# The router's logits computed with the weights stationary, in two halves of TensorE's array

## The chip, the cores and the metric

The kernel runs on one core of one Trainium2 chip. The metric is the device time of one execution in microseconds (us). Everything is fp32; a matrix product in fp32 shows as two passes in the trace (a weight load and a matmul each). A measurement is a median of several executions, and the profile is one execution recorded by itself.

## The reference, cut to what matters

One step of a decoder layer for a prompt of 1024 tokens and 8 decode tokens: a combined input projection, sliding-window attention and a Mamba-2 scan side by side, an output projection with a residual, and a mixture of 32 experts. The change is in the routing:

```python
h  = x + concat(attn, ssm) @ w_out
t  = rms_norm(h, norm2)
g_prob   = softmax(t @ w_grp + b_grp)               # 4 expert groups, top 1
e_logits = (t @ w_exp + b_exp).reshape(-1, 4, 8)    # 32 experts, those of the chosen group
e_top, e_idx = top_k(softmax(e_logits[chosen group]), 2)
```

So each token needs 4 + 32 = 36 logits over 1024 channels. The rest of the routing decides which slot of which expert a token takes, and the experts start from that table.

## The kernel before, in words

Each engine has its own program, written out by hand in the order in which it runs; engines wait for each other on semaphores. `now(engine, name, i)` waits until step `name` of item i is done, `last` until that of item i - 1 is. The kernel has three stages: a loop over 8 tiles of 128 tokens (projection, attention, scan), the stage of the output projection and the routing (392 to about 541 us of the span), and the 32 experts.

The middle stage goes through nine *places*: tiles 0 to 5, the 8 decode tokens (place 6), tiles 6 and 7 (places 7 and 8). `ORDER` lists them. For one place the steps are:

- TensorE, `pe_out` (L1774): the output projection, 8 k blocks for each of two column halves, 16 passes of 512 columns a half.
- VectorE, `dve_residual` (L957): adds the rows of x, a half at a time; both done is `hres`.
- TensorE, `pe_turn_t` (L1797): turns h into channels by tokens, into PSUM banks 5 and 6; waits for `hres`.
- ScalarE, `act_residual`: stores h and sums its squares; GpSimd, `pool_h`: the reciprocal root; VectorE, `dve_norm2` (L972): the normed rows t; ScalarE, `act_store_t`: stores them for the experts' gathers.
- ScalarE, `act_turned_t` (L696): copies the turned h out of banks 5 and 6 to `tT`; it stands behind `act_store_t` in ScalarE's order.
- TensorE, `pe_router` (L1802): 8 products, `tT` (128 tokens wide) stationary, `w_route` (36 columns) moving, summed in bank 7. The step's semaphore is `lgm`.
- VectorE, `dve_router` (L986): scales by the reciprocal root, adds the bias, finds the group and the two experts; ScalarE, `act_router`: the exponentials; TensorE, `pe_rank` (L1809), and VectorE, `dve_rank`: the slot numbers.

These steps are interleaved. While TensorE projects tile i + 1, the routing of tile i runs; on VectorE the second residual of tile i + 1 comes behind the routing of tile i, in program order. Into the same order the mixing of the decode tokens is laid: eight decode states, one for each decode token (`act_state`, then `dve_state`, then `pool_state`), from place 2 to place 4, with a gate and a mean over channels after the eighth (`dve_state_gate`, TensorE's `pe_state_mean`). On ScalarE states 6 and 7 come behind `act_turned_t` of place 4. On TensorE place 4 has the projection of tile 5: first half, router, turned prompt state, half of the second half, the state's mean, the rest, the ranks of place 4, the turn of tile 5.

The last place has nothing to hide behind: turn, copies (half by ScalarE, half by VectorE), router, `dve_router`, ranks, the matmuls that build the slot table (`pe_choices`), then GpSimd's gathers and the experts.

Of the kernel before, what the change touches and what calls it, by code (L numbers as in the profile page):

```python
# [68 lines left out]
C_DEAL = C_SLOT + 3  # L69
C_END = C_DEAL + P  # L70
RUNS = ROWS // 4
# [33 lines left out]
def shape_constants():  # L105

    c = np.zeros((P, C_END), np.float32)
    r, q = np.arange(P)[:, None], np.arange(P)[None, :]
    c[:, C_ID:C_ID + P] = r == q
    c[:, C_TRI:C_TRI + P] = r <= q  # L110
    c[:, C_STRICT:C_STRICT + P] = r < q
    c[:, C_ONES:C_ONES + P] = 1.0
    c[:, C_BAND:C_BAND + P] = np.where(q > r, 0.0, -BIG)
    c[:, C_BAND + P:C_BAND + 2 * P] = np.where(q <= r, 0.0, -BIG)
    c[:, C_IOTA:C_IOTA + NE] = np.arange(NE)
    i = np.arange(2 * TILES)
    c[:, C_CHOICE:C_CHOICE + 2 * TILES] = i // 2 * P + r - EMPTY
    c[0:ROWS, C_SLOT] = EMPTY
    c[ROWS:P, C_SLOT] = SEQ + np.arange(DEC)
    c[:, C_RANK:C_RANK + 2] = 2 * SEQ + r  # L120
    slot = np.arange(ROWS)
    c[:, C_DEAL:C_DEAL + ROWS] = slot % 4 * RUNS + slot // 4
    c[:, C_DEAL + ROWS:C_DEAL + P] = 2 * SEQ + np.arange(DEC)
    return c
# [11 lines left out]
def layer_kernel(nc, I, O):  # L136
    with ExitStack() as ctx:
# [20 lines left out]
        w_route = sb("w_route", [P, KC, NG + NE])  # L158
        b_route = sb("b_route", [P, NG + NE])
        par = sb("par", [P, PAR_END])  # L160
        norm1, norm2_chan, conv_w, conv_b, dt_bias, a_neg, d_skip, ssm_norm, qk_norm, sink = (par[:, at:at + n] for at, n in PAR_AT)
# [149 lines left out]
        for name in ("ssq xs xm xT tapa tapc projq projk projz proja projc qe qkv vc rawa dtp dl dta z rawc cumm cum ecd qsq qs qkr qkt qkc "  # L311
                     "se smax pexp prob ptm pta ptb pv at convd xcs xtm xtk xdt xde xd rmin rexpd cbm md ydm yf "
                     "stm std ysq ys yg ytm gt conva woa wob hra hres hsq hs td ttm tt lgm sel gex rsel rankm rankd").split():
            S[name] = sem("s_" + name)
# [5 lines left out]
        E_ = {}  # L320
        for name in ("turn xa xd up sil hid dn ready ya yd dec idx free").split():
            E_[name] = sem("e_" + name)
# [379 lines left out]
        def act_conv(act, tile):  # L702
            now(act, "convd", tile)
            last(act, "ydm", tile)
            act.activation(xc[:, :, :], cv[:, :, :], ACT.Silu).then_inc(S["xcs"], 1)

        def act_router(act, tile, n):
            now(act, "sel", tile)
            act.activation(rexp[0:n, :], lg[0:n, 0:NG], ACT.Exp, bias=rt[0:n, 0:1], accum_out=rt[0:n, 1:2])
            act.activation(rt[0:n, 3:4], e8[0:n, 1:2], ACT.Exp, bias=rt[0:n, 2:3]).then_inc(S["gex"], 1)  # L710

        @block.scalar
        def _(act):
            credit(act, "ssq tapa tapc qe qkv vc dl z rawa rawc ecd pexp pta at xcs xtk rexpd ysq hsq tt gex")
            act.sem_inc(mix_out, 16)
# [89 lines left out]
            act.wait_ge(T["cv"], 1)  # L805
            act.activation(st_xc[:, :, :], st_acc[:, :, :], ACT.Silu).then_inc(T["cv"], 1)
            act_router(act, 0, P)
            act_residual(act, 1)
            act_store_t(act, 1)

            act_turned_t(act, 1, P)
            act_scores()
            act_router(act, 1, P)
            act_residual(act, 2)
# [3 lines left out]
            act.wait_ge(T["xz"], 1)  # L818
            act_state(0)
            act_state(1)  # L820
            act_router(act, 2, P)
# [4 lines left out]
            act_state(2)  # L826
            act_state(3)
            act_state(4)
            act_router(act, 3, P)
# [4 lines left out]
            act_turned_t(act, 4, P)  # L834
            act_state(6)
            act_state(7)
            act_router(act, 4, P)
# [3 lines left out]
            act_turned_t(act, 5, P)  # L841
            act_residual(act, 6)
            act_turned_t(act, 6, DEC)
            act_router(act, 5, P)
            act_store_t(act, 6)
            act_router(act, 6, DEC)
            act_residual(act, 7)
            act_store_t(act, 7)

            act_turned_t(act, 7, P)  # L850
            act_router(act, 7, P)
            act_square(act, 8)
            act_turned_half(act, 8)
            act_store_h(act, 8)
            act_store_t(act, 8)
            act_router(act, 8, P)

# [186 lines left out]
        def _(dve):  # L1044
# [9 lines left out]
            dve.memset(mask[:, 0, :], -BIG)  # L1054
            dve.memset(lg[:, :], -BIG)
            dve.drain().then_inc(T["init"], 1)
            dve.wait_ge(first_in, 48)
# [479 lines left out]
        def _(pool):  # L1537
# [134 lines left out]
            pool.wait_ge(t_out, 16 * (TILES + 1))  # L1672
            pool.sem_inc(E_["ready"], 1)
            pool.wait_ge(T["slots"], 2)
# [122 lines left out]
        def pe_turn_t(pe, tile, n):  # L1797
            now(pe, "hres", tile)
            last(pe, "tt", tile)
            pe_turn_x(pe, back(tile)[0:n, :], ident[0:n, 0:n], n, (5, 6), S["ttm"])  # L1800

        def pe_router(pe, tile, n):  # L1802
            now(pe, "tt", tile)
            last(pe, "rankd", ranked(tile))
            for k in range(KC):
                ins = pe.matmul(bank[7][0:n, 0:NG + NE], tT[:, k, 0:n], w_route[:, k, :], start=k == 0, stop=k == KC - 1)  # L1806
            ins.then_inc(S["lgm"], 1)

# [6 lines left out]
        def _(pe):  # L1815
            pe.sem_inc(scored, 4)
            credit(pe, "xm projq projk projz proja projc cumm qkt ptm pv xtm ydm stm ytm woa wob ttm lgm rankm")
            pe.wait_ge(first_in, 48)
# [193 lines left out]
            def pe_routed(i):  # L2012
                pe_router(pe, i, width(ORDER[i]))

            def pe_ranked(i):
                pe_rank(pe, i, width(ORDER[i]))
# [9 lines left out]
            pe_routed(0)  # L2026
            pe_out(pe, 1, 1, rear)
            pe_head_scales()
# [7 lines left out]
            pe_rows_bc()  # L2036
            pe_out(pe, 2, 1)
            pe_ranked(1)
# [4 lines left out]
            pe_probs_turned()  # L2043
            pe_out(pe, 3, 1)
            pe_ranked(2)
# [3 lines left out]
            pe_routed(3)  # L2049
            pe_out(pe, 4, 1, front)  # L2050
            pe_values()
# [6 lines left out]
            pe_final_state()  # L2058
            pe_out(pe, 5, 1, front)
            pe_state_mean()  # L2060
# [4 lines left out]
            for k in range(KC):  # L2065
                pe_out_decode(pe, k)
                pe_out(pe, 6, 0, (k,))
            pe_routed(5)
            pe_turned(6)
            pe_out(pe, 6, 1, front)  # L2070
            pe_ranked(5)
            pe_out(pe, 6, 1, range(KC // 2, KC - 2))
            pe_routed(6)
            pe_out(pe, 6, 1, range(KC - 2, KC))

            pe_out(pe, 7, 0, front)
# [3 lines left out]
            pe.wait_ge(T["part"], 1)  # L2080
            pe_choices(range(0, half), early, pairs, stop=False)
            pe_out(pe, 7, 1, front)
            pe.wait_ge(T["part"], 3)
# [7 lines left out]
            pe.wait_ge(T["part"], 4)  # L2091
            pe_choices(range(EARLY - 4, EARLY - 2), early, pairs, start=False, stop=False)
            pe_ranked(8)
            pe.wait_ge(T["part"], 5)
# [97 lines left out]
```

## Time and profile before

| what | value |
|---|---|
| median of 3 runs | 762.32 us (760.96 to 762.87) |
| profiled execution, its own time | 761.4 us |
| its span, first to last instruction | 759.5 us |
| mean granted TensorE clock | 0.984 |
| TensorE busy | 725.7 us (96%) |
| VectorE busy | 495.3 us (65%) |
| ScalarE busy | 273.0 us (36%) |
| GpSimd busy | 248.5 us (33%) |

In the rows PE is TensorE, PEld its weight loads, DVE VectorE, ACT ScalarE, POOL GpSimd, and ACTq an issue of ScalarE's DMA queue; L1806 is line 1806 of the kernel. Times are in us from the start of the span. A row of the table of stretches gives start and end, length, then the busy time (instructions) of PE, PEld, DVE, ACT and POOL, the granted clock as a share of 2.4 GHz, the DMA engines' busy share and GB/s. A row of a list in order of time gives start, length, engine, line, operation, output and inputs, shapes; it may stand for several instructions of one kind (x16); its second number is the time from the start of the first to the end of the last, tail included, so rows overlap by that tail. In brackets is the idle time of the engine before the row and what ended it.

### The profile page before, as it was taken

To read this page: it belongs to the slowest core of one execution; us is meant where nothing else is said; L and a number is where in the kernel's file an instruction comes from. 1 tells how busy PE (TensorE), PEld (TensorE's weight loads), DVE (VectorE), ACT (ScalarE), POOL (GpSimd) and SP (SyncE) were. 2 spreads that over 40 slices of the span, in tenths; PEclk is the share of its full clock that TensorE was granted. 3 is DMA by queue.
4 is the path that set the end of the run, shared out by engine and by line. 5 is a ranking of instruction groups with operands and counts; after the bars stand their busy time and mean duration, and the time that the engine had idled before them with its cause. 6 is when DMAs were issued, how large, how long until landed. Compare 5 with 4: busy or idle time off the path is not lost.

```text
span 759.5 us, 13073 instructions
## 1 busy us (share of the span) xinstructions
PE 725.7 (96%) x4340; PEld 530.0 (70%) x4340; DVE 495.3 (65%) x1217; ACT 273.0 (36%) x653; POOL 248.5 (33%) x301
## 2 busy tenths in 40 slices
PE   4999999999999999999999999999499999999995
PEld 2958678785867778585655555356488888888884
DVE  2578979797896979799674467555524444444443
ACT  1355453544535354543543343111122222222221
POOL 0244233333423333342210023200334444444432
PEclk9999999999999999999999999999599999999998
DMA  9910301102030290104169677731369999999943
GB/s 303 391 37 1 114 1 62 52 26 89 0 112 0 81 285 8 55 0 115 62 194 294 246 292 253 252 117 44 115 206 345 340 343 335 339 346 336 349 94 40
DMA packets 58876, 126.74 MB, mean 167 GB/s; under 512 B 15940, under 2 KB 28260, under 8 KB 58684
## 3 DMA queue, kind: packets, MB, share of 16 engines
q1 hardware_dynamic: 47284, 99.94, 38.3%
q0 software_dynamic: 9216, 17.85, 9.9%
q10 hardware_dynamic: 2336, 8.46, 2.8%
q8 instruction: 20, 0.33, 0.2%
q14 instruction: 20, 0.16, 0.1%
HBM read 109.88 MB, written 33.16 MB: 188 GB/s over the span
## 4 chain that ended last, share of the span: by engine, by line
PE 53%; issue 16%; DVE 15%; POOL 5%; DVEq 4%; POOLq 3%; ACT 2%; DMA 1%; ACTq 0%
PE bank L2108 15%; PE bank L1782 10%; PE bank L2114 8%; DVE cv L1078 6%; PE bank L1715 5%; PE bank L1764 3%; PE bank L1724 3%; POOL rstd L1534 2%; POOLq L1577 2%; POOLq L1533 1%; DVEq L935 1%; DVEq L1076 1%; PE bank L1806 1%; POOL cv L1578 1%; DVE w_arena L1283 1%
## 5 line engine op out<-in xcount | busy, mean ns | idle before, releaser
L2108 PEld LDWEIGHTS bank<-w_arena 128*128 128x128 f32 x992 | 117.7, 195 | 15.6 <-issue 14.3
L2108 PE MATMUL bank<-w_arena 128*128 128x128 f32 x992 | 118.0, 278 | 0.9 <-ACT w_arena L865 0.9
L1782 PE MATMUL bank<-w_out_sb,mix_back 128*128 128x512 f32 x256 | 116.8, 600 | 0.0
L1782 PEld LDWEIGHTS bank<-w_out_sb,mix_back 128*128 128x128 f32 x256 | 46.3, 190 | 50.2 <-issue 50.0
L1724 PE MATMUL bank<-w_arena,tT 128*128 128x512 f32 (+1 forms) x192 | 73.1, 535 | 2.5 <-DMA w_arena<-in_w_in 2.5
L1472 DVE TENSOR_TENSOR w_arena<-w_arena,bank 128x128 f32<-128x128 f32 x32 | 9.2, 288 | 98.0 <-ACT w_arena L870 98.0
L1724 PE MATMUL bank<-w_arena,xT 128*128 128x512 f32 (+1 forms) x192 | 71.6, 526 | 0.0
L1078 DVE SCALAR_TENSOR_TENSOR cv<-raw,par,cv 128x128 f32<-128x128 f32 x192 | 68.9, 420 | 2.4
L1532 POOL TENSOR_TENSOR stat<-stat,eps 128x1 f32<-128x1 f32 (+4 forms) x35 | 9.6, 273 | 163.0 <-ACT junk L675 89.4
L2114 PE MATMUL bank<-w_arena 128*128 128x512 f32 x124 | 60.8, 613 | 0.7 <-DVE w_arena L1472 0.7
L1724 PEld LDWEIGHTS bank<-w_arena,tT 128*128 128x128 f32 x192 | 36.3, 194 | 33.9 <-issue 32.1
L1764 PEld LDWEIGHTS bank<-xT,w_arena 128*128 128x128 f32 x512 | 58.4, 192 | 0.5
L1764 PEld LDWEIGHTS bank<-tT,w_arena 128*128 128x128 f32 x512 | 58.2, 192 | 0.5 <-ACT qk L633 0.2
L1764 PE MATMUL bank<-xT,w_arena 128*128 128x128 f32 x512 | 58.5, 275 | 0.0
L1644 POOL DMA_INDIRECT out_y_prompt<-w_out_sb,idx_out x32 | 51.4, 1607 | 21.1 <-POOL idx_in L1631 12.4
L1764 PE MATMUL bank<-tT,w_arena 128*128 128x128 f32 x512 | 58.3, 275 | 0.0
L1724 PEld LDWEIGHTS bank<-w_arena,xT 128*128 128x128 f32 x192 | 35.6, 190 | 29.9 <-issue 28.1
L870 ACT ACTIVATE w_arena<-bank 128x128 f32<-128x128 f32 x32 | 8.9, 277 | 92.4 <-PE bank L2108 92.4
L1467 DVE TENSOR_TENSOR w_out_sb<-w_out_sb 32x1024 f32<-32x1024 f32 x32 | 39.1, 1222 | 1.1
L741 ACT ACTIVATE s<-s,top 128x256 f32<-128x256 f32 x64 | 31.6, 494 | 22.1 <-DVE top L1124 22.1
L1534 POOL TENSOR_TENSOR rstd<-stat,neg_half 128x1 f32<-128x1 f32 (+4 forms) x35 | 35.4, 1012 | 5.3 <-issue 0.4
L878 ACT ACTIVATE w_out_sb<-bank,gate_col 128x512 f32<-128x512 f32 x32 | 22.0, 687 | 41.6 <-PE bank L2114 33.4
(316 smaller groups left out, 1205.2 us busy)
## 6 DMA issues: line engine op xcount, KB each, us to landing
w_arena<-in_w_gate SPq DMA_DIRECT2D x31, 512.0 KB, 5.3
w_arena<-in_w_up SPq DMA_DIRECT2D x31, 512.0 KB, 6.3
w_arena<-in_w_down SPq DMA_DIRECT2D x31, 512.0 KB, 9.5
x<-in_x_prompt SPq DMA_DIRECT2D x16, 512.0 KB, 5.4
w_arena<-in_w_in SPq DMA_DIRECT2D x3, 2048.0 KB, 14.2
mix_back<-in_x_prompt_by_channel SPq DMA_DIRECT2D x8, 512.0 KB, 4.0
cum_rows<-cum_dram SPq DMA_DIRECT2D x8, 512.0 KB, 4.4
mix_dram<-mix SPq DMA_DIRECT2D x8, 512.0 KB, 5.2
```

The lines of the kernel that those rows point to most:

```text
L741: act.activation(s[:, hh, :], s[:, hh, :], ACT.Exp, bias=top[:, 1, hh:hh + 1], accum_out=top[:, 2, hh:hh + 1])
L878: act.activation(yo[w][:, 0:512], bank[6][:, :], ACT.Copy, scale=gate_col[w][:, 0:1]).then_inc(E_["ya"], 1)
L1078: dve.scalar_tensor_tensor(out=cv[:, c, :], in0=raw[:, c, k:k + P], scalar=conv_w[:, c, k:k + 1], in1=cv[:, c, :], op0=ALU.mult, op1=ALU.add)
L1467: dve.tensor_tensor(decoded[DEC_AT:P, :], decoded[DEC_AT:P, :], yo[w][DEC_AT:P, :], ALU.add).then_inc(E_["dec"], 1)
L1534: pool.tensor_tensor(rstd[0:n, col:col + count], stat[0:n, col:col + count], neg_half[0:n, 0:count], ALU.pow).then_inc(S[done], 1)
L1644: pool.indirect_dma_start(y_prompt, bass.IndirectOffsetOnAxis(ap=idx_out[w][:, :].bitcast(U32), axis=0), out, None, bounds_check=SEQ - 1, ...
L1715: ins = pe.transpose(bank[banks[k // 4]][:, (k % 4) * n:(k % 4 + 1) * n], cols, ids)
L1724: ins = pe.matmul(out, xT[u][:, k, 0:n], w_in[:, k, cols], start=k == 0, stop=k == KC - 1)
L1764: ins = pe.matmul(bank[half][:, c * P:(c + 1) * P], w_in[:, k, at:at + P], xT[u][:, k, :], start=k == 0, stop=k == KC - 1)
L1782: ins = pe.matmul(bank[out_bank(i, c)][:, :], mix_back[tile % 2][:, k, :], w_out[:, k, 512 * c:512 * c + 512], start=k == 0, stop=k == KC - 1)
L2108: ins = pe.matmul(out[:, a * P:(a + 1) * P], gu[:, a, k, :], xgT[w % 2][:, k, :], start=k == 0, stop=k == KC - 1)
L2114: ins = pe.matmul(bank[6 + c][:, :], hidT[w % 2], down[:, 512 * c:512 * c + 512], start=True, stop=True)
```

## The change

The router's operands change places. The 36 columns of `w_route` are stationary and the tokens move; k blocks 0 to 3 go to columns 0 to 35 of the array and k blocks 4 to 7 to columns 64 to 99, so that bank 5 gets two partial sums of the logits, by expert and token, at partitions 0 to 35 and 64 to 99. ScalarE copies both to a new tile `lgT` (`act_logits`, a new step `lgc`), which was cleared at the start. One more product (`pe_logits`) has `lgT` stationary over 100 partitions and a constant moving that has a one where the partition modulo 64 is the column: it turns the logits back to tokens by experts, adds the two parts, and writes them to bank 7 as before. `lgm` is now the end of that product. On TensorE `pe_logged(i)` mostly stands two k blocks of the projection behind the router; on ScalarE `act_logits` stands at a place of its own in the order. A semaphore that nothing waited for goes.

The diff, without the lists of semaphore names (`lgt` and `lgc` are added to them):

```diff
 C_DEAL = C_SLOT + 3
-C_END = C_DEAL + P
+C_PICK = C_DEAL + P
+C_END = C_PICK + NG + NE
 RUNS = ROWS // 4
...
     c[:, C_RANK:C_RANK + 2] = 2 * SEQ + r
+    c[:, C_PICK:C_END] = r % HD == np.arange(NG + NE)[None, :]
     slot = np.arange(ROWS)
...
         b_route = sb("b_route", [P, NG + NE])
+        lgT = sb("lgT", [P, P])
         par = sb("par", [P, PAR_END])
...
         E_ = {}
-        for name in ("turn xa xd up sil hid dn ready ya yd dec idx free").split():
+        for name in ("turn xa xd up sil hid dn ya yd dec idx free").split():
             E_[name] = sem("e_" + name)
...
 
+        def act_logits(act, tile, n):
+
+            now(act, "lgt", tile)
+            last(act, "lgm", tile)
+            for at in (0, HD):
+                ins = act.activation(lgT[at:at + NG + NE, 0:n], bank[5][at:at + NG + NE, 0:n], ACT.Copy)
+            ins.then_inc(S["lgc"], 1)
+
         def act_router(act, tile, n):
...
             act.activation(st_xc[:, :, :], st_acc[:, :, :], ACT.Silu).then_inc(T["cv"], 1)
+            act_logits(act, 0, P)
             act_router(act, 0, P)
...
             act_scores()
+            act_logits(act, 1, P)
             act_router(act, 1, P)
...
             act_state(0)
+            act_logits(act, 2, P)
             act_state(1)
...
             act_state(3)
+            act_logits(act, 3, P)
             act_state(4)
...
             act_state(6)
+            act_logits(act, 4, P)
             act_state(7)
...
             act_residual(act, 6)
+            act_logits(act, 5, P)
             act_turned_t(act, 6, DEC)
...
             act_store_t(act, 6)
+            act_logits(act, 6, DEC)
             act_router(act, 6, DEC)
...
             act_turned_t(act, 7, P)
+            act_logits(act, 7, P)
             act_router(act, 7, P)
...
             act_store_t(act, 8)
+            act_logits(act, 8, P)
             act_router(act, 8, P)
...
             dve.memset(lg[:, :], -BIG)
+            dve.memset(lgT[:, :], 0.0)
             dve.drain().then_inc(T["init"], 1)
...
             pool.wait_ge(t_out, 16 * (TILES + 1))
-            pool.sem_inc(E_["ready"], 1)
             pool.wait_ge(T["slots"], 2)
...
             now(pe, "hres", tile)
-            last(pe, "tt", tile)
+            last(pe, "tt lgc", tile)
             pe_turn_x(pe, back(tile)[0:n, :], ident[0:n, 0:n], n, (5, 6), S["ttm"])
...
             now(pe, "tt", tile)
+            for k in range(KC // 2):
+                for part in range(2):
+                    ins = pe.matmul(bank[5][part * HD:part * HD + NG + NE, 0:n], w_route[:, part * KC // 2 + k, :], tT[:, part * KC // 2 + k, 0:n],
+                                    start=k == 0, stop=k == KC // 2 - 1)
+            ins.then_inc(S["lgt"], 1)
+
+        def pe_logits(pe, tile, n):
+
+            now(pe, "lgc", tile)
             last(pe, "rankd", ranked(tile))
-            for k in range(KC):
-                ins = pe.matmul(bank[7][0:n, 0:NG + NE], tT[:, k, 0:n], w_route[:, k, :], start=k == 0, stop=k == KC - 1)
-            ins.then_inc(S["lgm"], 1)
+            both_parts = HD + NG + NE
+            pe.matmul(bank[7][0:n, 0:NG + NE], lgT[0:both_parts, 0:n], con[0:both_parts, C_PICK:C_END], start=True, stop=True).then_inc(S["lgm"], 1)
 
...
 
+            def pe_logged(i):
+                pe_logits(pe, i, width(ORDER[i]))
+
             def pe_ranked(i):
...
             pe_routed(0)
-            pe_out(pe, 1, 1, rear)
+            pe_out(pe, 1, 1, rear[:2])
+            pe_logged(0)
+            pe_out(pe, 1, 1, rear[2:])
             pe_head_scales()
...
             pe_rows_bc()
-            pe_out(pe, 2, 1)
+            pe_out(pe, 2, 1, range(0, 2))
+            pe_logged(1)
+            pe_out(pe, 2, 1, range(2, KC))
             pe_ranked(1)
...
             pe_probs_turned()
-            pe_out(pe, 3, 1)
+            pe_out(pe, 3, 1, range(0, 2))
+            pe_logged(2)
+            pe_out(pe, 3, 1, range(2, KC))
             pe_ranked(2)
...
             pe_routed(3)
-            pe_out(pe, 4, 1, front)
+            pe_out(pe, 4, 1, range(0, 2))
+            pe_logged(3)
+            pe_out(pe, 4, 1, range(2, KC // 2))
             pe_values()
...
             pe_final_state()
-            pe_out(pe, 5, 1, front)
+            pe_out(pe, 5, 1, range(0, 2))
+            pe_logged(4)
+            pe_out(pe, 5, 1, range(2, KC // 2))
             pe_state_mean()
...
             pe_routed(5)
+            pe_out(pe, 6, 1, range(0, 2))
+            pe_logged(5)
             pe_turned(6)
-            pe_out(pe, 6, 1, front)
+            pe_out(pe, 6, 1, range(2, KC // 2))
             pe_ranked(5)
...
             pe_out(pe, 6, 1, range(KC - 2, KC))
+            pe_logged(6)
 
...
             pe_choices(range(0, half), early, pairs, stop=False)
+            pe_logged(7)
             pe_out(pe, 7, 1, front)
...
             pe_choices(range(EARLY - 4, EARLY - 2), early, pairs, start=False, stop=False)
+            pe_logged(8)
             pe_ranked(8)
```

## Rows read from the trace of the kernel before

**Rows 1.** the table of stretches, its columns as told above.

```profile
392.00:529.00 137.00, 134.62 (x605) 75.04 (x604) 77.85 (x296) 36.32 (x107) 20.37 (x34) 1.00 0.64 224
529.00:534.00 5.00, 3.80 (x30) 3.50 (x29) 4.48 (x15) 1.75 (x3) 0.73 (x2) 0.94 0.28 110
534.00:546.00 12.00, 2.96 (x12) 2.50 (x12) 8.25 (x43) 0.57 (x3) 3.00 (x7) 0.50 0.23 80
```

**Rows 2.** TensorE in order of time: prices, and places 0 to 4.

```profile
401.01 1.87 PE L1806 MATMUL bank<-w_route,tT 128*128 128x36 f32 x16
402.71 3.68 PE L1782 MATMUL bank<-w_out_sb,mix_back 128*128 128x512 f32 x8
...
408.02 1.12 PE L1715 MATMUL bank<-con,x 128*128 128x128 f32 x8
...
453.88 1.87 PE L1806 MATMUL bank<-w_route,tT 128*128 128x36 f32 x16
...
478.74 0.30 PE L1989 MATMUL bank<-st_g,con 128*128 128x32 f32 x2
478.88 3.68 PE L1782 MATMUL bank<-w_out_sb,mix_back 128*128 128x512 f32 x8
```

**Rows 3.** the same list, passes in three column groups, and what follows them.

```profile
362.80 1.92 PE L1738 MATMUL bank<-w_arena,tT 128*8 128x128 f32 x48
364.65 0.71 PE L1865 MATMUL bank<-xc 128*128 128x128 f32 x4
```

**Rows 4.** VectorE in order of time: logits and residuals, places 0 to 3.

```profile
402.92 0.22 DVE L992 SCALAR_TENSOR_TENSOR lg<-bank,rstd,b_route 128x4 f32<-128x4 f32 x1 [4.37 <-PE bank L1806]
...
406.43 0.69 DVE L965 TENSOR_TENSOR x<-x,bank 128x512 f32<-128x512 f32 x1
...
419.80 0.22 DVE L992 SCALAR_TENSOR_TENSOR lg<-bank,rstd,b_route 128x4 f32<-128x4 f32 x1 [1.02 <-PE bank L1806]
...
427.10 0.69 DVE L965 TENSOR_TENSOR x<-x,bank 128x512 f32<-128x512 f32 x1 [1.28 <-PE bank L1782]
...
437.62 0.22 DVE L992 SCALAR_TENSOR_TENSOR lg<-bank,rstd,b_route 128x4 f32<-128x4 f32 x1 [1.02 <-PE bank L1806]
...
445.27 0.69 DVE L965 TENSOR_TENSOR x<-x,bank 128x512 f32<-128x512 f32 x1 [0.46 <-PE bank L1782]
...
457.02 0.21 DVE L992 SCALAR_TENSOR_TENSOR lg<-bank,rstd,b_route 128x4 f32<-128x4 f32 x1
```

**Rows 5.** ScalarE in order of time: decode states 6 and 7 at place 4.

```profile
470.48 2.44 ACT L787 ACTIVATE cv<-w_arena,st_dx 128x128 f32<-128x128 f32 x8
```

**Rows 6.** VectorE in order of time: decode state 7, and the residual of tile 5.

```profile
473.44 1.70 DVE L1283 SCALAR_TENSOR_TENSOR w_arena<-w_arena,st_sc,cv 128x128 f32<-128x128 f32 x4
...
483.58 0.68 DVE L965 TENSOR_TENSOR x<-x,bank 128x512 f32<-128x512 f32 x1
```

**Rows 7.** TensorE in order of time: router of place 4, turn of tile 5, router of place 7.

```profile
473.13 1.87 PE L1806 MATMUL bank<-w_route,tT 128*128 128x36 f32 x16
...
484.32 1.16 PE L1715 MATMUL bank<-con,x 128*128 128x128 f32 x8 [0.98 <-DVE x L965]
...
516.90 1.87 PE L1806 MATMUL bank<-w_route,tT 128*128 128x36 f32 x16
```

**Rows 8.** VectorE in order of time: logits and a residual at places 5 to 8.

```profile
500.06 0.22 DVE L992 SCALAR_TENSOR_TENSOR lg<-bank,rstd,b_route 128x4 f32<-128x4 f32 x1 [0.33 <-PE bank L1806]
...
507.44 0.21 DVE L992 SCALAR_TENSOR_TENSOR lg<-bank,rstd,b_route 8x4 f32<-8x4 f32 x1 [1.22 <-PE bank L1806]
...
510.56 0.69 DVE L965 TENSOR_TENSOR x<-x,bank 128x512 f32<-128x512 f32 x1
...
533.58 0.22 DVE L992 SCALAR_TENSOR_TENSOR lg<-bank,rstd,b_route 128x4 f32<-128x4 f32 x1
```

**Rows 9.** ScalarE in order of time: the last full turn's end, the last store.

```profile
516.09 0.59 ACT L700 ACTIVATE tT<-bank 128x512 f32<-128x512 f32 x1
...
533.69 0.33 ACTq L694 DMA_DIRECT2D t_dram<-t  x1
```

More of the change, by code:

```diff
@@ L312, in layer_kernel @@
                      "se smax pexp prob ptm pta ptb pv at convd xcs xtm xtk xdt xde xd rmin rexpd cbm md ydm yf "
-                     "stm std ysq ys yg ytm gt conva woa wob hra hres hsq hs td ttm tt lgm sel gex rsel rankm rankd").split():
+                     "stm std ysq ys yg ytm gt conva woa wob hra hres hsq hs td ttm tt lgt lgc lgm sel gex rsel rankm rankd").split():
             S[name] = sem("s_" + name)
@@ L713, in _ @@
         def _(act):
-            credit(act, "ssq tapa tapc qe qkv vc dl z rawa rawc ecd pexp pta at xcs xtk rexpd ysq hsq tt gex")
+            credit(act, "ssq tapa tapc qe qkv vc dl z rawa rawc ecd pexp pta at xcs xtk rexpd ysq hsq tt lgc gex")
             act.sem_inc(mix_out, 16)
@@ L1816, in _ @@
             pe.sem_inc(scored, 4)
-            credit(pe, "xm projq projk projz proja projc cumm qkt ptm pv xtm ydm stm ytm woa wob ttm lgm rankm")
+            credit(pe, "xm projq projk projz proja projc cumm qkt ptm pv xtm ydm stm ytm woa wob ttm lgt lgm rankm")
             pe.wait_ge(first_in, 48)
```

## The prediction, on record before the result was known

> **What bounds the kernel now.** I read the busy table by stages first. Routing lies in the stage of the output projection, 392 to 529 us: TensorE is busy in 134.62 of 137.00 us, VectorE in 77.85 [rows 1]. The reader is to see a stage that looks bound by TensorE, so that a shorter router looks like time won. Then I read TensorE's list in order of time for prices [rows 2, 3], and last the lists of VectorE and ScalarE [rows 4 to 9], because the change puts a round trip TensorE, ScalarE, TensorE in front of the logits that VectorE waits for. There the reader is to see how little room there is: VectorE stood idle before the router's result at places 0, 1 and 2 (4.37, 1.02, 1.02 us), and then had only 0, 1.28 and 0.46 us of idle time before the second residual of the next tile [rows 4]. TensorE's next turn waits for that residual. So what the rows say is that logits which come later delay TensorE, almost at once.
>
> **The change, part by part.**
>
> *The router on TensorE.* Before, 16 passes took 402.71 - 401.01 = 1.70 us [rows 2], 0.106 each. After, there are again 16 passes, now with 128 moving columns and 36 stationary ones, but two at a time. The nearest row is 48 passes in three column groups, most of 128 moving columns: 364.65 - 362.80 = 1.85 us, which is 16 slots of 0.107 and 0.14 over [rows 3]. So 8 slots and 0.14: 1.0 us. The ends: 0.85 with nothing lost, 1.84 if the halves do not overlap. The Trainium skill (TensorEngine Tiling (Array Packing), Key Properties) says that a change of the tiling mode drains the engine; the trace agrees as far as these 0.14 us go, and without them each logit would come 0.14 us sooner and the sum below would be some 0.7 us less.
>
> *The adding matmul.* Nearest row: a single fp32 product of 32 columns (two passes) keeps the next work off for 478.88 - 478.74 = 0.14 us, and its result is there after 0.30 [rows 2]. I take 0.2 of TensorE (ends 0.14 and 0.6, twice the 0.30, at half clock) and 0.35 until VectorE starts. TensorE's own gain for one tile is then 1.70 - 1.0 - 0.2 = 0.5 us.
>
> *The copies on ScalarE.* Two of 36x128. ScalarE's 128x128 activations run at 2.44 / 8 = 0.31 us [rows 5]; I take 0.55 for the two (ends 0.3 and 0.7).
>
> *What lies between.* TensorE runs two k blocks of the projection (four passes) before the adding matmul. Eight take 3.68 us with a tail of 1.87 - 1.70 = 0.17, so 0.44 each, 1.75 for four [rows 2]; this covers the copies (1.0 + 0.2 + 0.55 = 1.75 after the router's start, while the adding matmul is reached at 2.75), so TensorE does not stall there. But the logits come 1.0 + 1.75 + 0.35 = 3.1 us after the router's start, where they came after 402.92 - 401.01 = 1.91 [rows 2, 4]: 1.2 later. At places 1 and 2 short turns stand in between as well (four and eight passes, at the 0.07 of the two-pass product 0.3 and 0.55): 1.5 and 1.75 later.
>
> *Place by place*, each as the shift of TensorE's next turn:
> - Place 0: the residual of tile 1 moves from 406.43 to 407.6, with no idle time ahead of it [rows 4]; its result takes about 0.75 to reach TensorE, whose turn stood at 408.02 [rows 2]: +0.3.
> - Place 1: 0.3 + 1.5 less the 1.28 us of idle time [rows 4]: +0.5 in all.
> - Place 2: 0.5 + 1.75 less 0.46 [rows 4]: +1.8 in all.
> - Place 3: VectorE came to the logits at 457.02 without waiting; the new ones are there at 453.88 + 3.1 = 456.98 [rows 2, 4]. Nothing is added. ScalarE's fifth decode state, now queued behind the copies, is needed only after the routing.
> - Place 4: the copies stand between ScalarE's decode states 6 and 7. Both ran before, as eight activations from 470.48 to 472.92 [rows 5], ahead of the router that starts at 473.13 [rows 7]. Now state 7 waits behind copies that wait for the router: 473.13 + 1.2 + 0.55 + four activations (1.22) = 476.1. VectorE took state 7 at 473.44, and from there to the residual at 483.58 it runs through the states, the gate and the routing [rows 6]; TensorE's turn at 484.32 waited 0.98 us for it [rows 7]. So the whole 2.7 us goes through: +4.5 in all. TensorE stands some 2.9 us before the state's mean.
> - Places 5 and 6: logits of place 5 come at 500.06 + 1.4 (1.2, and a square ahead of the copies on ScalarE), the ranks need VectorE's 3.5 us more (402.92 to 406.43), so 504.95; TensorE has them then in front of 0.4 of ranking, four passes (1.75), the router of the 8 decode rows (0.5; ends 0.3 and 1.0), four passes, 0.35: the logits of place 6 at 509.7 instead of 507.44, +2.3. The residual after them had no idle time ahead of it (510.56) [rows 4, 8].
> - Place 7: the turned activations end at 516.09 + 0.59 = 516.68 [rows 9], now 2.3 later, and the router waits for them: 519.05 instead of 516.90 [rows 7]; its own gain of 0.5 taken off, +1.6 at the last turn.
> - Place 8: VectorE began at 533.58, when its own norm was done [rows 8]; the faster router gives nothing here. ScalarE's queue holds the store of that norm, issued 533.69 to 534.02 [rows 9], then the copies (to 534.65), then the matmul: 535.05 to 535.35. +1.6, with no cover, since the slot table, the gathers and the experts follow from it.
>
> The sum over the profiled execution: 4.5 + 1.6 + 1.6 = 7.7, 761.4 + 7.7 = 769.1 us. Against the median of 762.32 it is 770.0. I say 769.5. The memset and the 36 more constant columns lie in the start, off this path, and the semaphore that goes has no waiter: nothing.
>
> **The rivals.**
> - *TensorE falls to its lower clock in the new stalls* (about 2.2 us before the turn of tile 3, 2.9 at place 4). For: in 529 to 534 it idled 1.2 us of 5 and the granted clock was at 0.50, the 1.2 GHz level, from 534 on [rows 1]. Against: up to 529 it stayed at 1.00 through gaps as long as 0.98 us [rows 1, 7]. At half clock eight passes cost 3.5 us more; part of it is in VectorE's shadow. I put 2 to 4 us: 772.5. The Trainium skill (TensorE: Matmul & The Clock Gate, the two states) has an idle TensorE fall back to half rate, the page's reason for this case.
> - *TensorE's own order decides* (the other side). If what VectorE does between logits and residual fits under the projection, every place gives its 0.5 us and only the tail costs: -8 x 0.5 + 1.6 = -2.4, 759.0 us. It decides from 1.2 to 1.75 us of room between the routing and the residual on; for it speaks TensorE's 98% in the stage, against it the rooms of 0, 1.28 and 0.46 us [rows 1, 4].
> - *Only the held-back decode state costs*: the late logits are absorbed, place 4 is not: 2.7 - 4.0 + 1.6 = +0.3, 761.7.
> - *The halves do not overlap*: the change does not do what it says. Each router takes 1.84, the logits come 0.8 later at places 1, 2, 4, 5 and 6 and the gain is gone: some 4 more, 773.5. The three groups of [rows 3] speak against it.
>
> **How the numbers follow.** Forecast 0.52, lower clock 0.20, TensorE's order 0.10, only the state 0.10, no overlap 0.05, something longer than all of these 0.03. A measurement of this kernel can tell about 0.3% (2.3 us) from no change. Faster: nearly all of TensorE's order, which lies at that bound, and a little beside it, 0.11; within: only the state, and the low edge of the forecast, 0.11; slower: 0.78. With the short router (0.85), short copies and a matmul of 0.14 the forecast's sum falls to some +5.5, with long copies and the tail's matmul at half clock it is +9.5. The range goes from 763.0, below that, to 776.5, over the lower clock and the missing overlap.
>
> **What would show it.** In the profile after: routers of about 1.0 us with sixteen passes in pairs; the granted clock at 1.00 in 392 to 535 for the forecast, below it for the first rival; VectorE waiting for the adding matmul at places 0, 1, 2, 5 and 6 and not at 3; ScalarE's eight activations of states 6 and 7 split by a gap, with VectorE idle 2 to 3 us before state 7, and TensorE idle 2 to 3 us at the state's mean; in the tail 1.5 to 1.8 us of VectorE's idle time before the last logits. Wrong: TensorE without new idle time in the stage, or VectorE's second residuals still waiting for TensorE after the routing.

## The result, and the profile after

The changed kernel took 771.22 us (median of four, 769.96 to 772.27) against 762.48 us before: 1.0116 times as long (95% interval 1.0093 to 1.0138), 8.7 us slower. The forecast was 769.5, from 763.0 to 776.5. The profiled execution after took 771.45 us with a span of 769.5, 10.0 us above the span of the one before. In single executions TensorE's clock drops for a few microseconds within the stage, and such an execution is 1.5 to 4 us longer, which is why some medians below lie off the sum of their steps.

First the row of the table of stretches for the stage in the changed kernel; columns as before.

```profile
392.00:535.00 143.00, 132.81 (x630) 68.79 (x630) 77.12 (x295) 41.39 (x125) 20.45 (x34) 1.00 0.63 217
```

Against [rows 1] the clock is the same 1.00. The two stretches end at different points of the stage; from the stage's first turn to its last, TensorE is busy 129.93 us of 140.53, where before it was busy 131.02 of 133.81: less work in a longer stage. The first rival, the lower clock, did not happen in this execution. Next TensorE's list in order of time. The first list gives the turns before the change that neither [rows 2] nor [rows 7] shows, the second is the changed kernel.

```profile
395.81 1.05 PE L1715 MATMUL bank<-con,x 128*128 128x128 f32 x8
...
427.85 1.16 PE L1715 MATMUL bank<-con,x 128*128 128x128 f32 x8 [0.42 <-DVE x L965]
...
446.02 1.16 PE L1715 MATMUL bank<-con,x 128*128 128x128 f32 x8 [0.42 <-DVE x L965]
...
465.27 1.16 PE L1715 MATMUL bank<-con,x 128*128 128x128 f32 x8 [0.42 <-DVE x L965]
...
529.62 1.16 PE L1715 MATMUL bank<-con,x 128*128 128x128 f32 x8 [0.42 <-DVE x L965]
```

```profile
397.00 1.05 PE L1735 MATMUL bank<-con,x 128*128 128x128 f32 x8
...
402.29 1.07 PE L1826 MATMUL bank<-tT,w_route 128*36 128x128 f32 x16
403.29 1.98 PE L1802 MATMUL bank<-w_out_sb,mix_back 128*128 128x512 f32 x4
405.11 0.31 PE L1835 MATMUL bank<-con,lgT 100*128 100x36 f32 x2
405.25 1.96 PE L1802 MATMUL bank<-w_out_sb,mix_back 128*128 128x512 f32 x4
...
409.55 1.16 PE L1735 MATMUL bank<-con,x 128*128 128x128 f32 x8
...
429.89 1.16 PE L1735 MATMUL bank<-con,x 128*128 128x128 f32 x8 [1.28 <-DVE x L985]
...
449.47 1.15 PE L1735 MATMUL bank<-con,x 128*128 128x128 f32 x8 [2.31 <-DVE x L985]
...
468.54 1.16 PE L1735 MATMUL bank<-con,x 128*128 128x128 f32 x8 [0.61 <-DVE x L985]
...
484.03 0.41 PE L2017 MATMUL bank<-st_g,con 128*128 128x32 f32 x2 [2.21 <-DVEq L1320]
...
489.84 1.16 PE L1735 MATMUL bank<-con,x 128*128 128x128 f32 x8 [0.98 <-DVE x L985]
...
524.97 1.07 PE L1826 MATMUL bank<-tT,w_route 128*36 128x128 f32 x16 [0.83 <-ACT tT L703]
526.26 2.00 PE L2024 MATMUL bank<-s 128*128 128x64 f32 x16 [0.22 <-DVE s L1292]
...
537.53 1.16 PE L1735 MATMUL bank<-con,x 128*128 128x128 f32 x8 [0.41 <-DVE x L985]
```

The router is 403.29 - 402.29 = 1.00 us instead of the 1.70 of [rows 2], the adding matmul keeps TensorE for 0.14, so the work did shrink. But there is new idle time, in brackets: 1.28, 2.31 and 0.61 us before the turns of tiles 2, 3 and 4 (0.42 each before), 2.21 at the state's mean, 0.83 before the router of place 7. The row at 484.32 in [rows 7] has become 489.84. Then VectorE.

```profile
405.46 0.22 DVE L1012 SCALAR_TENSOR_TENSOR lg<-bank,rstd,b_route 128x4 f32<-128x4 f32 x1 [5.74 <-PE bank L1835]
...
423.06 0.22 DVE L1012 SCALAR_TENSOR_TENSOR lg<-bank,rstd,b_route 128x4 f32<-128x4 f32 x1 [2.71 <-PE bank L1835]
...
441.61 0.22 DVE L1012 SCALAR_TENSOR_TENSOR lg<-bank,rstd,b_route 128x4 f32<-128x4 f32 x1 [2.96 <-PE bank L1835]
...
460.59 0.22 DVE L1012 SCALAR_TENSOR_TENSOR lg<-bank,rstd,b_route 128x4 f32<-128x4 f32 x1
...
479.51 1.14 DVE L1304 SCALAR_TENSOR_TENSOR w_arena<-w_arena,st_sc,cv 128x128 f32<-128x128 f32 x4 [2.71 <-ACT cv L798]
...
543.09 0.22 DVE L1012 SCALAR_TENSOR_TENSOR lg<-bank,rstd,b_route 128x4 f32<-128x4 f32 x1 [1.52 <-PE bank L1835]
```

In [rows 4] the idle time before the logits was 4.37, 1.02 and 1.02 us; it is 5.74, 2.71 and 2.96, still none at place 3. At place 4 state 7 [rows 6] is taken at 479.51 after 2.71 us of idle time; before, it had none. In the tail the logits wait 1.52 us, where [rows 8] have none. Last ScalarE.

```profile
473.77 1.27 ACT L798 ACTIVATE cv<-w_arena,st_dx 128x128 f32<-128x128 f32 x4
477.62 0.56 ACT L715 ACTIVATE lgT<-bank 36x128 f32<-36x128 f32 x2 [2.59 <-PE bank L1826]
478.20 1.28 ACT L798 ACTIVATE cv<-w_arena,st_dx 128x128 f32<-128x128 f32 x4
...
541.60 0.33 ACTq L697 DMA_DIRECT2D t_dram<-t  x1
542.03 0.55 ACT L715 ACTIVATE lgT<-bank 36x128 f32<-36x128 f32 x2 [2.71 <-DVE t L997]
```

The eight activations that stood together in [rows 5] are split: state 6 at 473.77, then 2.59 us of waiting for the router, the copies, and state 7 at 478.20. In the tail the copies start when the store of [rows 9] has been issued.

### The profile page after: what moved, and what is told of

Read it like the earlier page. It is cut to its first block and busy times, and to the rows that moved or that the text cites. A ratio compares the mean times of both kernels' runs of the same rounds, so it can differ in the third digit from the quotient of the medians.

```text
span 769.5 us, 13140 instructions
## 1 busy us (share of the span) xinstructions
PE 724.8 (94%) x4358; PEld 523.2 (68%) x4358; DVE 495.0 (64%) x1218; ACT 277.8 (36%) x671; POOL 250.1 (32%) x301
## 5 line engine op out<-in xcount | busy, mean ns | idle before, releaser
L1802 PE MATMUL bank<-w_out_sb,mix_back 128*128 128x512 f32 x256 | 118.5, 602 | 0.0
L1488 DVE TENSOR_TENSOR w_out_sb<-w_out_sb 32x1024 f32<-32x1024 f32 x32 | 39.1, 1222 | 1.1
```

What stands on the lines that cost most here:

```text
L1488: dve.tensor_tensor(decoded[DEC_AT:P, :], decoded[DEC_AT:P, :], yo[w][DEC_AT:P, :], ALU.add).then_inc(E_["dec"], 1)
L1802: ins = pe.matmul(bank[out_bank(i, c)][:, :], mix_back[tile % 2][:, k, :], w_out[:, k, 512 * c:512 * c + 512], start=k == 0, stop=k == KC - 1)
```

## The experiments

All times are compared with the changed kernel (771.2 us) or with the kernel before, which ran beside every experiment (761.2 to 761.6 us). The changed kernel ran beside the kernel before when that took 762.5 us, so the ratios are the better comparison; those of e1 to e3 have intervals that overlap the changed kernel's (1.0093 to 1.0138), and what each of their steps gave back is read from the traces.

**State 7 ahead of the copies (e1).**

```diff
             act_state(6)
-            act_logits(act, 4, P)
             act_state(7)
+            act_logits(act, 4, P)
```

> The changed kernel with one step moved: at place 4 ScalarE runs decode state 7 ahead of the copies of the logits, as it ran before the change. Theory (VectorE's order sets TensorE's next turn, and state 7 is held up by the copies): VectorE takes state 7 without the 2.71 us of idle time, TensorE's 2.21 us at the state's mean go, the turn of tile 5 comes 2.7 us earlier: 771.2 - 2.7 = 768.5 us. Rival (TensorE's own order decides, VectorE's delays are absorbed later): within 0.5 us of 771.2.

Measured: 770.31 us (1.0100 times before, 1.0070 to 1.0131), not 768.5. The step itself came as expected: TensorE's list for this kernel has no wait at the state's mean, and from the turn of tile 4 to that of tile 5 it takes 488.53 - 469.47 = 19.06 us instead of 489.84 - 468.54 = 21.30.

```profile
448.87 1.97 PE L1735 MATMUL bank<-con,x 128*128 128x128 f32 x8 [2.30 <-DVE x L985]
...
469.47 1.16 PE L1735 MATMUL bank<-con,x 128*128 128x128 f32 x8 [0.60 <-DVE x L985]
...
488.53 1.16 PE L1735 MATMUL bank<-con,x 128*128 128x128 f32 x8 [0.98 <-DVE x L985]
...
504.04 1.07 PE L1826 MATMUL bank<-tT,w_route 128*36 128x128 f32 x16
```

What took the gain back in the median is the clock: the two executions with a mean granted clock of 0.984 took 767.6 and 768.1 us, the three with 0.980 took 771.6 to 772.4. The table of stretches of the same execution has it at half twice:

```profile
449.00:451.00 2.00, 2.00 (x9) 1.98 (x10) 0.90 (x6) 1.15 (x2) 0.51 (x3) 0.50 0.88 321
451.00:453.00 2.00, 2.00 (x4) 0.71 (x3) 1.28 (x1) 0.00 (x0) 0.34 (x1) 0.71 0.04 12
...
491.00:493.00 2.00, 2.00 (x10) 0.20 (x9) 0.89 (x1) 0.00 (x0) 0.94 (x3) 0.50 0.00 0
```

From the turn of tile 3 to that of tile 4 this execution needs 20.60 us where the changed kernel needed 19.07, and from the turn of tile 5 to the router of place 5 15.51 instead of 13.93: 1.5 and 1.6 us for two drops. The first came after TensorE had idled 2.30 us before the turn of tile 3, a wait that the profile of the changed kernel has as well, without a drop. So the first rival is real, but it differs from execution to execution.

**The last copies ahead of the store (e2).** In place 8 `act_logits` stands before `act_store_t`.

> The changed kernel with one step moved: at place 8 ScalarE copies the logits ahead of the store of the normed rows, not behind it. Theory (in the tail the copies wait for a norm that they don't need): the logits of place 8 come about when VectorE ends its norm, VectorE's 1.52 us of idle time ahead of them fall to 0.1 or less, 771.2 - 1.5 = 769.7 us. Rival (the longer chain itself, three engines instead of one, costs the 1.5 us wherever the copies stand): 771.2.

Measured: 770.45 us (1.0102, 1.0063 to 1.0140), 0.8 less where 1.5 were expected, and by the ratio no clear gain. Its profiled execution has one drop of the clock (0.50 from 451 to 453 us), which makes the way from the turn of tile 3 to that of tile 4 1.7 us longer. VectorE's list shows the tail itself:

```profile
542.44 1.28 DVE L997 SCALAR_TENSOR_TENSOR t<-x,rstd,norm_sb 128x1024 f32<-128x1024 f32 x1
543.79 0.22 DVE L1012 SCALAR_TENSOR_TENSOR lg<-bank,rstd,b_route 128x4 f32<-128x4 f32 x1
```

The norm ends at 543.72 and the logits follow at 543.79, without idle time. From the last turn to the experts' first turn it takes 17.14 us; the changed kernel took 18.54, the kernel before 16.96. So 1.4 of the tail's 1.6 us was the store in front of the copies, which waits for the norm, and not the longer chain.

**The adding matmul one block earlier (e3).** At places 0 to 2, for example:

```diff
-            pe_out(pe, 2, 1, range(0, 2))
+            pe_out(pe, 2, 1, range(0, 1))
             pe_logged(1)
-            pe_out(pe, 2, 1, range(2, KC))
+            pe_out(pe, 2, 1, range(1, KC))
```

> The changed kernel with the adding matmul one k block of the projection behind the router, not two, at places 0, 1 and 2. TensorE's work is the same. Theory (late logits delay the residual, and with it the turn): the logits come 0.87 us earlier at each of the three, and the turn of tile 3 comes 2.0 to 2.3 us earlier, 769.0 us. Rival (TensorE's own order decides): the same time, 771.2, or more by up to 0.5 us for each place where TensorE now waits for the copies.

Measured: 769.55 us (1.0087, 1.0054 to 1.0119). From the first turn of the stage to that of tile 3 it takes 50.66 us, in the changed kernel 52.47, before 50.21: 1.8 us came back with TensorE's work unchanged. At place 2 TensorE waits 0.39 us for the copies, which there stand behind decode state 0.

**All moves together (e4).** e1, e2 and e3, and at places 5 and 6 one block as well, place 5's copies ahead of the square.

> The three moves together, and at places 5 and 6 the adding matmul one block earlier too, with place 5's copies ahead of the square of the decode rows. Theory: the sum of 2.7, 1.5, 2.2 and 1.7 us, 763.1 us, the time of the kernel before the change within 0.3%. If the moves only shift waits from one place to the next, 767 to 770.

Measured: 762.66 us (1.0006 times before, 0.9986 to 1.0026), against 763.1 forecast. In TensorE's list the turn of tile 5 and the last turn lie 88.78 and 134.42 us behind the first turn of the stage (396.22); in the kernel before it is 88.51 and 133.81, in the changed kernel 92.84 and 140.53.

```profile
485.00 1.16 PE L1735 MATMUL bank<-con,x 128*128 128x128 f32 x8 [0.98 <-DVE x L985]
...
530.64 1.16 PE L1735 MATMUL bank<-con,x 128*128 128x128 f32 x8 [0.42 <-DVE x L985]
```

**Late logits in the kernel before (e5).** The old router, later in TensorE's order at places 0, 1 and 2:

```diff
+            pe_out(pe, 1, 1, rear[:2])
             pe_routed(0)
-            pe_out(pe, 1, 1, rear)
+            pe_out(pe, 1, 1, rear[2:])
...
-            pe_routed(1)
             pe_rows_bc()
-            pe_out(pe, 2, 1)
+            pe_out(pe, 2, 1, range(0, 2))
+            pe_routed(1)
+            pe_out(pe, 2, 1, range(2, KC))
...
```

> The kernel before the change, with its old router; at places 0, 1 and 2 the router stands two k blocks of the projection later in TensorE's order (and behind the short turns at places 1 and 2). TensorE's work is exactly the same, and no engine gets a step more. Theory (logits that come later than VectorE's idle room delay the next residual, and with it TensorE): the logits come 1.75, 2.2 and 2.3 us later, the turn of tile 3 comes 3.0 to 3.8 us later, and the end too: 3.4 us slower than the kernel before. Rival (TensorE's own order decides): no change, within 0.5 us.

Measured: 764.56 us beside 761.31 (1.0040, 1.0025 to 1.0054), 3.2 us slower. The same wait before the turn of tile 3 appears as in the changed kernel, and it lies 53.88 us behind the stage's first turn instead of 50.21, 3.7 later; the last turn is 3.7 later as well.

```profile
448.99 1.16 PE L1715 MATMUL bank<-con,x 128*128 128x128 f32 x8 [2.30 <-DVE x L965]
...
532.61 1.16 PE L1715 MATMUL bank<-con,x 128*128 128x128 f32 x8 [0.42 <-DVE x L965]
```

So late logits alone do it, without the new router; here they came, counted from the turn ahead of each, 1.7, 2.2 and 2.5 us later than in the kernel before, where the change made them 1.35, 1.7 and 1.95 us later.

**State 7 held in the kernel before (e6).** One wait more on ScalarE, between states 6 and 7 of place 4:

```diff
             act_state(6)
+            now(act, "lgm", 4)
             act_state(7)
```

> The kernel before the change, with one wait more: at place 4 ScalarE's decode state 7 waits until the logits of place 4 are done. No work is added. Theory (state 7 heads a chain of VectorE and GpSimd that ends at the turn of tile 5): state 7 starts at 475.0 instead of 471.7 us, VectorE takes it 2.8 us later, and the kernel is 2.8 us slower. Rival (the delay is absorbed by the projection): no change.

Measured: 764.85 us beside 761.31 (1.0048, 1.0031 to 1.0065), 3.5 us slower. TensorE's list shows a wait at the state's mean, as in the changed kernel, and the turn of tile 5 lies 91.45 us behind the first turn instead of 88.51: 2.9 later, and it stays 2.9 to 3.1 to the experts. The delay is not absorbed.

```profile
480.69 0.41 PE L1990 MATMUL bank<-st_g,con 128*128 128x32 f32 x2 [1.97 <-DVEq L1300]
480.94 5.38 PE L1783 MATMUL bank<-w_out_sb,mix_back 128*128 128x512 f32 x8
...
487.09 1.16 PE L1716 MATMUL bank<-con,x 128*128 128x128 f32 x8 [0.41 <-DVE x L966]
```

But the held state is not all of the 2.9 us. The eight passes behind the wait take 5.38 us, where [rows 2] have 3.68: the clock of this execution drops there, as its table of stretches and VectorE's list show.

```profile
480.00:490.00 10.00, 8.89 (x36) 4.34 (x40) 6.36 (x33) 1.72 (x5) 3.77 (x4) 0.83 0.63 231
```

```profile
486.35 0.69 DVE L966 TENSOR_TENSOR x<-x,bank 128x512 f32<-128x512 f32 x1 [0.50 <-PE bank L1783]
```

Up to the step before this residual VectorE is 2.35 us later than in the kernel before, counted from the stage's first turn; then it waits 0.50 us for the slowed projection, where it did not wait before [rows 6]. So the held state gives 2.35 us and the drop the other 0.6.

**One column half (e7).**

```diff
-            for at in (0, HD):
+            for at in (0,):
...
-            for k in range(KC // 2):
-                for part in range(2):
-                    ins = pe.matmul(bank[5][part * HD:part * HD + NG + NE, 0:n], w_route[:, part * KC // 2 + k, :], tT[:, part * KC // 2 + k, 0:n],
-                                    start=k == 0, stop=k == KC // 2 - 1)
+            for k in range(KC):
+                ins = pe.matmul(bank[5][0:NG + NE, 0:n], w_route[:, k, :], tT[:, k, 0:n], start=k == 0, stop=k == KC - 1)
```

> The changed kernel with all eight k blocks in one column half, one after the other, and one copy instead of two (the second part stays zero). If two halves run at the same time in the changed kernel, the router goes from 1.0 to 1.7 to 1.8 us, the logits come 0.75 us later at places 0 to 5 and 7, each counted in the time because VectorE or TensorE waits at each, and the last copies get 0.25 us shorter: 4 to 5 us slower than the changed kernel, 775 to 776 us. If the halves did not overlap: the same time.

Measured: 777.83 us (1.0207, 1.0190 to 1.0223), 6.6 us above the changed kernel, more than the 4 to 5 expected. The router is 403.64 - 401.78 = 1.86 us long instead of 1.00:

```profile
401.78 1.94 PE L1825 MATMUL bank<-tT,w_route 128*36 128x128 f32 x16
403.64 1.55 PE L1802 MATMUL bank<-w_out_sb,mix_back 128*128 128x512 f32 x3
...
409.30 0.41 PE L1837 MATMUL bank<-both,con 128*128 128x32 f32 x2 [0.50 <-DVE both L1042]
```

So the halves do run at the same time, and the delay of the logits is counted place by place: places 0, 2 and 3 each take 0.85 to 0.87 us longer than in the changed kernel, and the turn of tile 5 comes 6.2 us later (99.00 against 92.84 us behind the first turn). Some 1.7 us of these are a drop of the clock between 410 and 420 us (0.83 in that stretch), at place 1, soon after a wait of 0.50 us, the row at 409.30; a second drop, from about 489 to 493 us, cost some 0.6 in the way that e6 shows.

**A mixed kernel (e8) and a clean loop (e9, e10).** The new router where its logits are in time, the old one at places 2, 5, 6 and 8; e1's order on ScalarE and one block at places 0 and 1.

> The new router only where its logits come early enough: places 0, 1 (adding matmul one block behind), 3, 4 (decode state 7 ahead of the copies) and 7; the old router at 2, 5, 6 and 8. Theory: TensorE keeps its 0.5 us at places 0, 1 and 7 and loses nothing elsewhere: the turn of tile 2 0.8 us and the last turn 1.3 to 1.5 us earlier than in the kernel before, 1.5 us faster than it (0.2%). If the gain is lost wherever VectorE waits, the same time as before.

Measured: 761.26 beside 761.31 us (0.9999, 0.9987 to 1.0011). The stage behaves as expected (the turn of tile 2 0.7 us and the last one 1.2 us earlier, from the stage's first turn), yet the time is the same. About 0.6 us of it is lost ahead of the stage, in a loop that no edit touches; what is left, 0.6 us, is less than the interval can tell from no change. The first of the four lists below is the kernel before, the second the changed one: the turn of the keys in the fourth and the fifth tile.

```profile
169.91 0.60 PE L1839 MATMUL bank<-con,qkr 128*128 128x128 f32 x4
...
214.65 0.60 PE L1839 MATMUL bank<-con,qkr 128*128 128x128 f32 x4
```

```profile
170.35 0.60 PE L1867 MATMUL bank<-con,qkr 128*128 128x128 f32 x4
...
215.71 0.60 PE L1867 MATMUL bank<-con,qkr 128*128 128x128 f32 x4
```

44.74 us for this tile before, 45.36 after; from the first of these turns to the eighth 308.24 and 308.90. The clearing of `lgT` had put one instruction in front of VectorE's loop. It was moved to GpSimd, in the changed kernel (e9) and in the mixed one (e10):

```diff
-            dve.memset(lgT[:, :], 0.0)
...
             pool.memset(eps[:, :], EPS)
+            pool.memset(lgT[:, :], 0.0)
```

> The changed kernel with the clearing of lgT on GpSimd instead of VectorE. In the traces of all kernels with the change the loop over the eight tiles, whose code the change does not touch, takes 308.85 to 308.90 us between the first and the eighth turn of the keys, where the kernels without it take 308.23 or 308.24, and VectorE's short gaps without a releaser lie at other instructions. Theory: the one instruction more ahead of VectorE's loop shifts its code, and with it where these gaps fall; without that instruction the loop takes 308.2 us and the gaps lie where they lay before. Rival (the larger tables in memory, or ScalarE's or TensorE's own code, cost it): 308.9 us as in the changed kernel.

> The mixed kernel (new router at places 0, 1, 3, 4 and 7 alone) with the clearing of lgT on GpSimd. If the theory of the shifted code holds, 0.6 us less than the mixed kernel and 1.5 to 1.7 less than the kernel before (0.2%); if not, the same as the mixed kernel, 761.3 us.

Measured, e9: one execution, 773.27 us with three drops of the clock, so its time says little; but its loop takes 307.45 us, where 308.2 was expected. e10: 760.63 beside 761.25 us (0.9985, 0.9974 to 0.9995), 0.6 us less where 1.5 to 1.7 were expected, its loop 307.43 us. The same tile in e9 and in e10:

```profile
170.60 0.60 PE L1867 MATMUL bank<-con,qkr 128*128 128x128 f32 x4
...
214.54 0.60 PE L1867 MATMUL bank<-con,qkr 128*128 128x128 f32 x4
```

```profile
170.15 0.60 PE L1881 MATMUL bank<-con,qkr 128*128 128x128 f32 x4
...
214.11 0.60 PE L1881 MATMUL bank<-con,qkr 128*128 128x128 f32 x4
```

43.94 and 43.96 us. So the extra time goes when the one instruction leaves VectorE, with the tables and the other edits in place. Tile by tile e9 even agrees with the kernel before within 0.01 us (44.12, 43.75, 44.01, then 43.75, 44.12 and 43.75 in both), where the changed kernel differs in four of the seven; only the tile shown is 0.80 us shorter than before. Why is not settled: the theory was that the place of VectorE's code in memory counts, but then the loop should have come back to 308.2, and GpSimd's code moved too. e10 is the only kernel here whose interval lies below the kernel before, by 0.15%; the rest of its forecast is not accounted for.

## Why the prediction was right

The mechanism was right, and so were most of the terms. The time lay inside the range, but the range is 13.5 us wide, more than the whole effect, so the turns of TensorE say more than the total. The new idle time stands where it was forecast, and undoing each step (e1 to e4) or putting it alone into the kernel before (e5, e6) moved TensorE's turns as the step said, though not always the median (e1, e2).

| step | forecast | measured |
|---|---|---|
| router on TensorE | 1.0 us | 1.00 |
| adding matmul: TensorE, until VectorE starts | 0.2, 0.35 | 0.14, 0.35 |
| two copies | 0.55 | 0.56 |
| logits after the router's start, places 0, 1, 2 | 3.1, 3.4, 3.65 | 3.17, 3.51, 3.76 |
| turn of tile 1, 2, 3 | +0.3, +0.5, +1.8 | +0.3, +0.85, +2.3 |
| turn of tile 4 (place 3 adds nothing) | +1.8 | +2.1 |
| turn of tile 5 (state 7) | +4.5 | +4.3 |
| router of place 7 | +6.6 | +6.9 |
| last turn | +6.1 | +6.7 |
| last logits | +7.7 | +8.3 |

The shifts are counted from the stage's first turn, which in the two profiles stands at 395.81 and 397.00.

- *Places 1 and 2* were sized too small by 0.3 and 0.1 us: at each the router started 0.1 us later behind the turn, and the logits came 0.1 us later behind the router, than the sum had it; at place 1 VectorE's way from the logits to the residual took another 0.1.
- *Place 4* was 2.25 us, not 2.7. VectorE did take state 7 2.8 us later than TensorE's shift up to there, but the four operations then took 1.14 us where [rows 6] have 1.70, which took 0.56 back. Before, GpSimd had been at work beside them; that this is the reason is not shown. Alone, in e1, the step gave back 2.24.
- *Places 5 to 7* were 2.4 us, not 1.6, the largest error of the sum within the stage: the router of place 7 came 2.55 us later than TensorE's shift up to place 4, not 2.15, and of its gain of 0.5 us 0.16 was left at the last turn. Behind it TensorE waited 0.22 us for VectorE's `s` (the row at 526.26). No run undoes these places alone.
- *The rival of the two-sided kind*, TensorE's own order, failed at the point where it decides: VectorE's room was less than the delay at places 0 to 2, and e5 with TensorE's work unchanged was 3.2 us slower. "Only the held-back decode state" failed with e3, and "the halves do not overlap" with e7.
- *The lower clock* came true in part: not in the profile of the changed kernel, but in nine drops in the profiles of e1, e2, e6, e7 and e9. Six of them cost 1.5 to 1.7 us each, less than the 2 to 4 us put on it; the other three, at place 4, where VectorE is late too, cost 0.6 (e6, e7, e9). The Trainium skill (TensorE: Matmul & The Clock Gate, the two states) gives 1.2 GHz for an idle or cold TensorE, which is the 0.50 of those stretches, though TensorE is busy through them. That the same wait (2.31 and 2.30 us) is followed by a drop in one execution and not in another is this case's own reading.
- *Not foreseen*: the 1.19 us ahead of the stage. Of these 0.53 lie in the opening, which differs between executions of every kernel here (the first turn of the keys lies at 37.3 to 39.1 us); in the changed kernel's profile the first products wait for a reciprocal root on GpSimd that took 1.64 us, and 0.57 in the profile before. The other 0.66 are from the loop. The prediction had put the memset at nothing, "off this path": its own 0.17 us are, what its place did to the loop is not (e9). With the 8.3 us up to the last logits and 0.5 us more in the experts' stage, which takes 212.1 to 213.4 us from kernel to kernel, these make the 10.0 us between the two profiles; the medians differ by 8.7.

## What to carry to other kernels

A result that takes one more trip between engines is not free because its own work got cheaper: before moving it, look for the first step behind it on the engine that reads it, and at the idle time of that engine there; if that is less than the delay, TensorE pays. A new step on an engine with one queue stands in front of all later steps of that queue, so what it waits for holds them too; put it behind those that are ready. And place the halves of a changed step by what is due next, since the same work took 1.0116, 1.0087 and 1.0006 times as long as the kernel before in three orders.

## What the runs showed of the hardware

Two column groups of 36 stationary columns run side by side: 16 passes of 128 moving columns took 1.00 us in two groups and 1.86 in one. The old router's 16 passes, with 36 moving columns, took hardly less than the latter, 1.70 us [rows 2]. TensorE's granted clock can drop to 0.50 for 3 to 4 us within a busy stage. Nine drops in five of the twelve profiles came after waits of 1.78 to 2.30 us (six), of 0.27 and 0.98 us (one, in e1), and of only 0.50 and 0.51 us (one each in e7 and e9); in other executions waits as long were followed by none. And the place of one instruction ahead of a loop went with the loop's time: 308.2 us without the instruction, 308.9 with it on VectorE, 307.4 with it on GpSimd, each repeated within 0.05 us in every kernel of its kind.
